# Opening of a transformer block on eight cores: order of the first loads, of the squares and of the first tile's matmuls

**Profile.** The page is one execution under the profiler, slowest core; times in us unless marked ns, Lnnn a source line. Parts: engine busy times, 40 slices in busy tenths (PEclk is TensorE's granted clock), DMA queues, the critical chain, the costliest instruction groups (busy, mean ns, idle before and its releaser), DMA issues.

```text
span 866.3 us, 12354 instructions; the slowest of 8 cores (863.3 to 866.3 us)
## 1 busy us (share of the span) xinstructions
PE 839.1 (97%) x4924; PEld 788.6 (91%) x4924; DVE 669.6 (77%) x959; ACT 398.9 (46%) x490; POOL 54.2 (6%) x43
## 2 busy tenths in 40 slices
PE   3999999999999999999999999999999999899997
PEld 2999999999999999999999989988997787888886
DVE  2889977886567757775776966967999986989986
ACT  4534423343133313341442344464233678698875
POOL 2400000000000000000000431100000003100000
PEclk9999999999999999999999999999999999999999
DMA  8220213123112411141114125557243476899993
GB/s 241 100 98 1 98 53 142 51 97 128 61 29 77 146 49 49 50 146 50 49 65 179 56 91 181 191 191 247 98 137 106 143 246 219 274 343 345 343 330 137
DMA packets 20937, 122.06 MB, mean 141 GB/s; under 512 B 2448, under 2 KB 2704, under 8 KB 9104
## 3 DMA queue, kind: packets, MB, share of 16 engines
q1 hardware_dynamic: 19872, 118.80, 40.1%
q10 hardware_dynamic: 864, 1.95, 0.7%
q0 software_dynamic: 144, 0.52, 0.2%
HBM read 120.74 MB, written 0.52 MB: 140 GB/s over the span
## 4 chain that ended last, share of the span: by engine, by line
PE 88%; DVE 5%; ACT 2%; DMA 2%; issue 1%; POOL 1%; SPq 0%; DVEq 0%; ACTq 0%
PE ps L563 11%; PE ps L564 11%; PE ps L565 11%; PE ps L644 9%; PE ps L645 9%; PE ps L641 9%; PE ps L593 9%; PE ps L595 9%; PE ps L597 9%; DVE w_lo L1404 3%; DMA x_t<-x_in 2%; POOL y L543 1%; ACT w_hi L1098 1%; PE ps L832 1%; DVE denom L1679 0%
## 5 line engine op out<-in xcount | busy, mean ns | idle before, releaser
L1084 ACT ACTIVATE w_hi<-raw 128x1024 fp32r<-128x1024 f32 (+1 forms) x109 | 100.7, 930 | 159.6 <-PE ps L641 67.9
L1395 DVE TENSOR_TENSOR w_lo<-raw,w_hi 128x1024 fp32r<-128x1024 f32 (+1 forms) x109 | 116.8, 1078 | 43.2 <-ACT w_hi L1084 42.7
L1098 ACT ACTIVATE w_hi<-raw 128x1024 fp32r<-128x1024 f32 x98 | 102.8, 1059 | 86.6 <-PE ps L563 79.8
L1404 DVE TENSOR_TENSOR w_lo<-raw,w_hi 128x1024 fp32r<-128x1024 f32 x98 | 120.8, 1252 | 26.8 <-ACT w_hi L1098 26.4
L593 PE MATMUL ps<-f_hi,w_hi 128*128 128x352 f32 x352 | 113.1, 323 | 1.2 <-DVE f_lo L1526 1.2
L595 PE MATMUL ps<-f_lo,w_hi 128*128 128x352 f32 x352 | 113.2, 322 | 0.0
L644 PE MATMUL ps<-h_lo,w_hi 128*128 128x352 f32 x288 | 92.9, 322 | 0.0
L645 PE MATMUL ps<-h_hi,w_lo 128*128 128x352 f32 x288 | 92.9, 322 | 0.0
L641 PE MATMUL ps<-h_hi,w_hi 128*128 128x352 f32 x288 | 92.8, 322 | 0.0
L597 PE MATMUL ps<-f_hi,w_lo 128*128 128x352 f32 x352 | 84.9, 323 | 0.0
L563 PE MATMUL ps<-h_hi,w_hi 128*128 128x288 f32 (+2 forms) x224 | 72.5, 324 | 0.0
(11 more groups left out here) (208 smaller groups left out, 1780.7 us busy)
## 6 DMA issues: line engine op xcount, KB each, us to landing
raw<-w_slabs SPq DMA_DIRECT2D x64, 1024.0 KB, 5.3
raw<-w_slabs SPq DMA_DIRECT2D x18, 768.0 KB, 5.0
late_raw<-w_slabs SPq DMA_DIRECT2D x13, 1024.0 KB, 13.5
last_raw<-w_slabs SPq DMA_DIRECT2D x11, 1024.0 KB, 18.3
raw<-w_slabs SPq DMA_DIRECT2D x18, 256.0 KB, 3.4
later_raw<-w_slabs SPq DMA_DIRECT2D x4, 1024.0 KB, 19.5
x_t<-x_in ACTq DMA_DIRECT2D x5, 352.0 KB, 14.8
x_t<-x_in SPq DMA_DIRECT2D x3, 352.0 KB, 14.6
```

What stands on the lines that cost most here:

```text
L1098: a.activation(ring_slab(w_hi, s), raw_slab(s), ACT.Copy).then_inc(slab_rounded, 1)
L1395: v.tensor_tensor(ringed(w_lo, first, n, wide), staged(d, at, n, wide), ringed(w_hi, first, n, wide).bitcast(F32), ALU.subtract).then_inc( ...
L1404: v.tensor_tensor(ring_slab(w_lo, s), raw_slab(s), ring_slab(w_hi, s).bitcast(F32), ALU.subtract).then_inc(slab_split, 1)
```

**Starting point.**

| what | value |
|---|---|
| time, median of 3 runs | 868.43 us (867.12 to 868.46) |
| the profiled execution | 868.03 us; span 866.3 us on the slowest core, cores 863.3 to 866.3 us |
| TensorE (PE) busy | 839.1 us, 97% |
| VectorE (DVE) busy | 669.6 us, 77% |
| ScalarE (ACT) busy | 398.9 us, 46% |
| GpSimd (POOL) busy | 54.2 us, 6% |
| chain that ended last | PE 88%, DVE 5%, ACT 2%, DMA 2%, issue 1%, POOL 1% |
| PE in the first two of 40 slices (21.7 us each) | 3 tenths, then 9 or more |
| 0 to 10 us / 10 to 20 us: PE busy | 0.00 us / 5.54 us |
| 0 to 10 us / 10 to 20 us: moved by DMA | 175 GB/s / 313 GB/s |

**Task.**

```python
def rmsnorm(x, g):
    xf = x.astype(jnp.float32)
    y = xf * lax.rsqrt(jnp.mean(xf * xf, axis=-1, keepdims=True) + EPS)
    return (y * g.astype(jnp.float32)).astype(x.dtype)

def swiglu_ffn(h, w_gate, w_up, w_down):
    return (jax.nn.silu(h @ w_gate) * (h @ w_up)) @ w_down

x = x + 0.5 * swiglu_ffn(rmsnorm(x, ffn1_norm[l]), ffn1_w_gate[l], ffn1_w_up[l], ffn1_w_down[l])
...
```

**Change tried.** The norm vectors (48 columns) are loaded alone, by GpSimd's queue; the convolution taps, the rest of the same array, come later from SyncE's. The first 1 MB of weights comes in four pieces, and its layout is such that piece g holds gate and up of inner tiles 2g and 2g+1. The loads of x alternate between the two queues. The first tile's matmuls go by inner tile, gate and up together, those with the high part of x ahead of those with the low part. VectorE, not GpSimd, adds the squares of the first norm, between its other work, and a new semaphore counts them; ScalarE and VectorE split the four granules one at a time, between the tiles of x.

```diff
@@ F_OPS @@
-        _n = min(2, _w - _first, RING - (_g + _first) % RING)
+        _n = min(2 if _d else 1, _w - _first, RING - (_g + _first) % RING)
@@ sync @@
-            for i in range(2):
-                sp.dma_start(flat(staged(0, 3 + 2 * i, 2)),
-                             w_slabs[0][:, i * SLAB:(i + 1) * SLAB]).then_inc((first_landed, load_landed[0])[i], 16)
-            for d in range(1, KT // 2):
+            for i in range(4):
+                sp.dma_start(flat(staged(0, 3 + i, 1)), w_slabs[0][:, i * GRANULE:(i + 1) * GRANULE]).then_inc(
+                    first_landed[i] if i < 3 else load_landed[0], 16)
+                d = 2 * i + 1
                 sp.dma_start(x_t[:, d], x_in[d]).then_inc(x_loaded[d], 16)
...
                 if d == 2:
                     sp.dma_start(const[:, :], consts).then_inc(const_loaded, 16)
+                    sp.dma_start(vec[:, V_TAPS:N_VEC], vecs[:, V_TAPS:N_VEC]).then_inc(taps_loaded, 16)
@@ gpsimd @@
-            add_squares(0)
-            add_squares(1)
+            pool.dma_start(vec[:, 0:V_TAPS], vecs[:, 0:V_TAPS]).then_inc(vec_loaded, 16)
+            for i in range(KT):
+                pool.wait_ge(squared, KT + i + 1)
...
@@ tensor @@
-                pe.wait_ge(square_added, KT * (n + 1))
+                pe.wait_ge(square_added if n else first_added, KT)
...
-            for k0 in range(0, KT, 4):
+            for k in range(KT):
+                g = k // 2
+                pe.wait_ge(granule_split, g + 1)
+                pe.wait_ge(prep_rounded, k + 1)
+                for part, start in ((w_hi, k == 0), (w_lo, False)):
+                    for w in range(2):
+                        for h in range(2):
+                            pe.matmul(pair(B_TILE[0] + 2 * w)[:, h], part[:, g, cols(2 * w + k % 2)],
+                                      h_hi[:, k, cols(h, PART)], start=start, stop=False)
+                pe.wait_ge(prep_ready, k + 1)
                 for w, done in enumerate((gate_ready, up_ready)):
-                    g = 2 * w + k0 // 4
-                    pe.wait_ge(granule_split, 2 * w + 2)
-                    for k in range(k0, k0 + 4):
-                        pe.wait_ge(prep_ready, k + 1)
-                        _, end = both_parts(B_TILE[0] + 2 * w, g, k % 4, (h_hi[:, k], h_lo[:, k]), k == 0, k == KT - 1)
-                    if k0 + 4 == KT:
+                    for h in range(2):
+                        end = pe.matmul(pair(B_TILE[0] + 2 * w)[:, h], w_hi[:, g, cols(2 * w + k % 2)],
+                                        h_lo[:, k, cols(h, PART)], start=False, stop=k == KT - 1)
+                    if k == KT - 1:
                         end.then_inc(done, 1)
@@ scalar @@
             act.dma_start(x_t[:, 0], x_in[0]).then_inc(x_loaded[0], 16)
-            act.dma_start(vec[:, :], vecs).then_inc(vec_loaded, 16)
...
-            for d in range(KT // 2, KT):
+            for d in range(2, KT, 2):
                 act.dma_start(x_t[:, d], x_in[d]).then_inc(x_loaded[d], 16)
...
-                    act.wait_ge(square_added, KT * n + i - 1)
+                    act.wait_ge(square_added if n else first_added, i - 1)
...
-            split_to(2)
+            split_to(1)
             act.wait_ge(vec_loaded, 16)
             for d in range(KT):
                 act.wait_ge(x_loaded[d], 16)
                 a.activation(h_hi[:, d], x_t[:, d], ACT.Copy,
                              scale=vec[:, V_NORM1 + d:V_NORM1 + d + 1]).then_inc(prep_rounded, 1)
-                if d == 0:
-                    split_to(4)
+                split_to(min(d + 2, 4))
                 square(0, d)
@@ vector @@
+            split_to(1)
             for d in range(KT):
-                if d < 2:
-                    split_to(2 * d + 2)
...
                 prep(0, d, V_NORM1)
+                split_to(min(d + 2, 4))
+                if d == 1:
+                    dve.wait_ge(squared, 2)
+                    v.tensor_tensor(acc[:, :], squares2[:, 0], squares2[:, 1], ALU.add).then_inc(first_added, 2)
+                elif d:
+                    dve.wait_ge(squared, d + 1)
+                    dve.wait_ge(first_added, d)
+                    v.tensor_tensor(acc[:, :], acc[:, :], squares2[:, d % 2], ALU.add).then_inc(first_added, 1)
@@ _loads @@
+            if i == 0:
+                yield np.stack([g.reshape(P, 4, 2 * P), u.reshape(P, 4, 2 * P)], axis=2).reshape(P, 2 * SLAB)
+                continue
```

More of the change, by code:

```diff
@@ L335, in build_block @@
         slab_loaded = [sem(f"slab_loaded{i}") for i in range(N_SLOTS)]
-        first_landed = sem("first_landed")
+        first_landed = [sem(f"first_landed{i}") for i in range(3)]
+        taps_loaded, first_added = sem("taps_loaded"), sem("first_added")
         load_landed = [sem(f"load_landed{i}") for i in range(2)]
@@ L508, in _ @@
             p = nc.gpsimd
[L510 to L521, removed]
-            add_squares(0)
-            add_squares(1)
+            pool.dma_start(vec[:, 0:V_TAPS], vecs[:, 0:V_TAPS]).then_inc(vec_loaded, 16)
+            for i in range(KT):
+                pool.wait_ge(squared, KT + i + 1)
+                if i == 0:
+                    pool.wait_ge(mean_ready, 1)
+                    pool.wait_ge(w_made, FT - PLAIN)
+                    p.tensor_copy(acc[:, :], squares2[:, i % 2]).then_inc(square_added, 1)
+                else:
+                    pool.wait_ge(square_added, i)
+                    p.tensor_tensor(acc[:, :], acc[:, :], squares2[:, i % 2], ALU.add).then_inc(square_added, 1)
             pool.wait_ge(prep_ready, 2 * KT)
@@ L1071, in split_to @@
                     d, at, first, n, wide = F_OPS[ops_done[0]]
-                    if d == 0 and at == 3:
-                        act.wait_ge(first_landed, 16)
+                    if d == 0 and at < 6:
+                        act.wait_ge(first_landed[at - 3], 16)
                     else:
@@ L1456, in _ @@
                 if i == 0:
-                    dve.wait_ge(square_added, KT)
+                    dve.wait_ge(first_added, KT)
                 v.tensor_tensor(parts(gbuf), pair(B_TILE[i]), parts(rstd[:, :]), ALU.mult).then_inc(gate_scaled, 1)
@@ L1619, in conv_steps @@
                     k = vec[:, V_TAPS + i * TAPS + TAPS - 1 - o:V_TAPS + i * TAPS + TAPS - o]
+                    if n == 0:
+                        dve.wait_ge(taps_loaded, 16)
                     if n % (2 * TAPS) == 0:
```

**After the run.** New time over old: 0.9958, so close to no change.

| | before | after |
|---|---|---|
| time, median, in the runs made together | 867.79 us (6 runs) | 864.71 us (6 runs) |
| ratio after / before, 95% interval | | 0.9958 [0.9946, 0.997] |
| the profiled execution, and its span | 868.03 us, 866.3 us | 864.40 us, 862.6 us |
| span of the cores | 863.3 to 866.3 us | 859.0 to 862.6 us |
| first matmul, over the 8 cores | 11.37 to 13.28 us | 9.84 to 13.24 us |

The kernel became 0.42% faster, 3.6 us by the ratio. A second set of five runs of the change gave 864.21 us beside 868.1 us, ratio 0.9954 [0.9941, 0.9966].

The account below looks back on a forecast made before the run. The opening was taken to bound the kernel: 16.6 + 12 x 0.29 + 58 x 0.16 = 29.4 us, about 31 with statistics and gaps, 6 us earlier than before, giving 862.3 us, range 859.3 to 865.4.

Parts of the forecast that it names:

- What the opening ends earlier, the span ends earlier: From the statistics on TensorE runs without a gap, so the span should end earlier by what the opening before them gains.
- The vectors' wait is taken away, TensorE starts at 9 us: At the kernel's start, ScalarE no longer waits for vectors until 11.15 us; TensorE starts at 9 us instead of 13.28.
- the sum: First tile's end: dense work from 16.6 us, 12 matmuls at 0.29, 58 at 0.16; with statistics and gaps about 31 us.
- ScalarE stands still for the third and fourth piece, until about 15 to 17 us: In the opening, x tiles 2 and 3 wait on ScalarE behind weight pieces three and four until about 15 to 17 us.
- VectorE gets the adds, I count them as free: In the opening, VectorE takes over the adds, GpSimd no longer works beside it, so they were counted at no cost.
- The strongest other side, the slow pace for the whole tile: Gaps keep TensorE slow for the whole first tile: end at 38 us, 1 us later, 869.6 us; slower had chance 0.04.

**Why the prediction was right, with too large a gain.**

**The main cause: order and adds together.** The change gains 0.42% (ratio 0.9958, 3.6 us), because each arriving tile of x now feeds 12 matmuls instead of 6, and because VectorE, no longer slowed by GpSimd's adds, makes the low parts faster than TensorE uses them: one every 1.67 us, against a tile every 1.95 us. Either part of the change without the other gains nothing that the time shows. With only the old order put back the kernel took 870.02 us, ratio 1.002 [1.0011, 1.003]. With only GpSimd's adds put back it took 867.88 us, ratio 0.9999 [0.9989, 1.0009]. In both runs the new loads and splits stayed; no run added one part by itself to the kernel before. The trace of the kernel before fits: TensorE did not wait from 21.23 to 35.70 us, although four low parts took 8.73 us there, so in the old order quicker low parts had nothing to shorten in that stretch.

**Where the 3.6 us come from.** On the slowest profiled cores the stretch without gaps begins with the matmuls of tile 3: at 21.23 us before and at 22.11 after, 0.9 us later. ScalarE takes up tile 3 1.9 us later (21.10 against 19.23), and 1.0 us of that is won back because the matmuls with its high part no longer wait for its low part. From there to the statistics it takes 14.47 us before and 9.98 after. Of these 4.5 us, 18 fewer matmuls at 9.98 / 60 = 0.166 us are 3.0, and the quicker pace of the 78 (14.47 / 78 = 0.186 before) is 1.5. 4.5 - 0.9 = 3.6, which is what the statistics gained (32.09 against 35.70 us).

**"What the opening ends earlier, the span ends earlier": right.** From the end of the statistics to the end of the span it is 829.4 us before, 829.3 after, and 829.3 to 829.4 on the slowest core with the old order, with GpSimd's adds, and with the later splits.

**"The vectors' wait is taken away, TensorE starts at 9 us": wrong, and the sum did not hang on it.** The 24 KB on GpSimd's queue take 7.5 to 10.9 us from issue to landing over the cores, the 148 KB on ScalarE's queue took 8.0 to 10.0. TensorE starts at 11.68 us on the slowest core and at up to 13.24 on others. Of the 1.6 us by which that is earlier than the 13.28 of before, 0.5 are the vectors (tile 0 is taken up at 10.66 against 11.15) and the rest is the start on the high part alone. On the slowest core tile 3 set the end of the opening, not this start. These are the issues of the slowest profiled core, after and then before:

```profile
vec<-vecs POOLq DMA_DIRECT2D x1, 24.0 KB, 9.4
```

```profile
vec<-vecs ACTq DMA_DIRECT2D x1, 148.0 KB, 10.0
```

With the old load put back the kernel took 864.07 us, ratio 0.9951 against 0.9954 and 0.9958 for the change. The Trainium skill, "DMA: Bandwidth & Descriptors", section "Anatomy of one DMA — SWDGE (gpsimd) path", fits 2.0 us and the bytes at 436 GB/s to one such load; an estimate by it for 24 KB is 2.1 us. The 7.5 to 10.9 us measured here do not agree. The DMA engines were busy for 0.67 of the first 10 us and for all of the next 10; that the sharing with those loads makes the difference was not tried.

**"ScalarE stands still for the third and fourth piece, until about 15 to 17 us": right in kind, too early in size.** On the slowest core the pieces were taken up at 16.77 and 19.88 us, so dense work started at 22.11 us and not at 16.6. This was the mis-sized term of the sum. It was partly paid back: 60 matmuls were left, not 70, and none of them slow. The end came at 33.27 us, against a forecast of 31. That dense work 5.5 us later than forecast moved the end by only 2.3 us was luck and not a part of the sum. With pieces 2 to 4 split behind tiles 1, 3 and 5 the statistics started about 1 us earlier over eight cores, in traces; the times (0.9942 [0.9925, 0.996]) do not separate it from the change. So that hold is a likely part of the 2.5 us that the forecast gain (6.1 us) had too much; how much of it is not settled.

**"VectorE gets the adds, I count them as free": right for the sum, and it missed their worth.** The forecast gave the gain to the order and the vectors. The adds are indeed free: VectorE fits the add between two low parts and still keeps ahead of TensorE. But with GpSimd adding and all else as in the change the kernel took 867.88 us: each low part of x then takes 2.3 us instead of 0.95, more than the 1.95 us in which TensorE uses a tile, and tile 7, rounded by 27.73 us, gets its low part at 33.84.

**The strongest other side, the slow pace for the whole tile: did not happen.** The granted clock is 1.00 from 0 to 40 us in both kernels, yet matmuls of 352 columns start 0.29 us apart at first (352 / 0.29 is the 1.2 GHz level) and 0.16 later, near the 2.4 GHz level. After the change TensorE worked almost without a gap from 11.68 us and was quick from 15.49, and the waits of 1.33 and 0.93 us that followed did not slow it again. Before, with 6 matmuls between waits, it stayed slow from 13.28 to 24.91 us; with the old order put back, until 26.77. With the weight pieces split later it stayed slow from 12.89 to about 18.5 us although no wait interrupted it; why it took longer there is open.

**What to carry to other kernels.**

When inputs arrive one by one, give each all the work that it can feed before the next is waited for, and check that the engine which prepares the input keeps that rate: here either half without the other bought nothing, and both together 0.42%. In the program of an in-order engine, do not put the wait for a load ahead of work that is needed sooner: here ScalarE stood still for weight pieces while tiles of x were due, and moving those waits back brought the statistics about 1 us forward in the traces. A smaller transfer on another queue need not land earlier; read its landing time before counting on it.

**What was not expected of the hardware.**

VectorE and GpSimd slowed each other heavily on float32 operations with two inputs of 128 x 704: VectorE's went from 0.95 to 2.3 us, and six adds of GpSimd took 13.38 us, 2.2 us each, where one that began while VectorE stood idle took 1.70. A 128x512 split of VectorE went from 0.69 to 2.19 us. The Trainium skill, "SBUF — State Buffer", section "SBUF: two separate sides", says that the two engines share a pair of ports which one of them holds for a whole instruction while the other waits; the trace agrees in kind: a low part that began 0.79 us behind that add took 1.66 us and ended 0.75 us behind it. In size it is a little less than one operation of each in turn, 2.3 us against 0.95 + 1.70 = 2.65.

The eight cores do not open alike: with the same program the statistics started at 28.3 to 32.1 us after the change and at 32.8 to 35.7 before it. The mean core gained 4.1 us, the slowest 3.6, and the slowest sets the time.
